# Two passes and two halves: the value matmuls of the second attention, and the order of two loads behind x

## What was changed

The value product of the second attention takes two passes in place of three. The high part of V of one head (64 columns) and its low part (64 columns) now stand side by side in one tile of weights (`E_VP[g][:, side, k, :]`), so that one matmul gives the product with both, in rows 0 to 63 and 64 to 127 of PSUM. This is done with the high and with the low part of the softmax, and the two row blocks have to be added afterwards. Each side has its own 256 columns of bank 2, so the bank now holds one half of a head, and is read for each half: by ACT twice (rows 0 to 63), and by DVE four times, twice to subtract ACT's result and twice to add rows 64 to 127. `half_side` changes so that both sides of a half stand in one iteration. The zeros of `E_VP` and their semaphore are gone.

Apart from that, the 13 `ada_pair` products, one in each of the steps 3 to 15 before, are two in step 2 and one in each of the steps 3 to 13 now; SP waits for `x` before it issues the gate's three loads; and `turn_second_gate` stands behind `side_by_side`, not in it.

```
-        E_VP = [[ar[:, o:o + 8 * P].rearrange("p (s k c) -> p s k c", s=2, k=4)
-                 for o in (8192 + 6144 * g + 5120, 20480 + 1024 * g)] for g in range(2)]
+        E_VP = [ar[:, o:o + 8 * P].rearrange("p (s k c) -> p s k c", s=2, k=4)
+                for o in (8192 + 5120, 8192 + 6144 + 5120)]
...
-        ADA_PAIRS = (0, 0, 0, 1, 1, 1, 1, 1, 1, 1, 1, 1, 1, 1, 1, 1)
+        ADA_PAIRS = (0, 0, 2, 1, 1, 1, 1, 1, 1, 1, 1, 1, 1, 1)
...
-                    if 0 <= s < 32 and s + 2 + late(s) + (s > 0 and s % 4 == 0) == w]
+                    if 0 <= s < 32 and s + 2 + late(s) + (s > 0 and s % 2 == 0) == w]
...
                     sp.wait_ge(s_split, SPL0["even_out"] + 1)
+                    sp.wait_ge(s_ld["x2"], 16)
                     for p in range(3):
...
-            side_by_side(3, TILE0["odd_in"], SPL0["odd_in"], lambda b, k: H[b][:, k, :], "n1", extra=turn_second_gate)
+            side_by_side(3, TILE0["odd_in"], SPL0["odd_in"], lambda b, k: H[b][:, k, :], "n1")
+            turn_second_gate()
...
-                if side == 0 and half % 2 == 0 and head >= 1:
-                    pe.wait_ge(bt["ylo"], head)
+                if side == 0 and half >= 1:
+                    pe.wait_ge(bt["ylo"], 2 * half)
                 pieces = (BANDED if g else GLOBAL)[half % 2]
                 for c, (k, q0, q1) in enumerate(pieces):
-                    for q, (a, b) in enumerate(PASSES):
-                        mm = pe.matmul(pb[:, 2, q0 * P:q1 * P], E_VP[g][a][:, side, k, :],
+                    o0 = 2 * P * side + (q0 - 2 * (half % 2)) * P
+                    for b in range(2):
+                        mm = pe.matmul(pb[:, 2, o0:o0 + (q1 - q0) * P], E_VP[g][:, side, k, :],
                                        E_PT[side][b][:, k, q0 * P:q1 * P],
...
-                    pe.wait_ge(bt["ylo"], k + 1)
+                    pe.wait_ge(bt["ylo"], 4 * k + 4)
...
-                    if s % 4 == 3:
-                        head = s // 4
-                        act.wait_ge(bt["o"], 2 * head + 2)
-                        act.activation(Y2[0][:, head, :], pb[:, 2, :], ACT.Copy).then_inc(bt["yhi"], 1)
+                    if s % 2 == 1:
+                        half, head = s // 2, s // 4
+                        act.wait_ge(bt["o"], half + 1)
+                        for side in range(2):
+                            act.activation(Y2[0][64 * side:64 * side + 64, head, 2 * P * (half % 2):2 * P * (half % 2) + 2 * P],
+                                           pb[0:64, 2, 2 * P * side:2 * P * side + 2 * P], ACT.Copy).then_inc(bt["yhi"], 1)
...
-                        dve.wait_ge(bt["yhi"], head + 1)
-                        dve.tensor_tensor(Y2[1][:, head, :], pb[:, 2, :], Y2[0][:, head, :].bitcast(F32),
-                                          ALU.subtract).then_inc(bt["ylo"], 1)
...
+                        dve.wait_ge(bt["yhi"], 2 * half + 2)
+                        for side in range(2):
+                            rows = slice(64 * side, 64 * side + 64)
+                            dve.tensor_tensor(nb[rows, 2, cols], pb[0:64, 2, 2 * P * side:2 * P * side + 2 * P],
+                                              Y2[0][rows, head, cols].bitcast(F32), ALU.subtract).then_inc(bt["y0"], 1)
+                        for side in range(2):
+                            rows = slice(64 * side, 64 * side + 64)
+                            dve.wait_ge(bt["y0"], 2 * half + side + 1)
+                            dve.tensor_tensor(Y2[1][rows, head, cols], pb[64:128, 2, 2 * P * side:2 * P * side + 2 * P],
+                                              nb[rows, 2, cols], ALU.add).then_inc(bt["ylo"], 1)
```

More of the change, by code:

```diff
@@ L347, in build @@
                                             "oln", "ors", "y", "yhi", "ylo", "dg", "oad", "c")}
-        bt = {n: sem("attn2_" + n) for n in ("s", "mx", "e", "sink", "r", "p", "t", "hi", "lo", "o", "yhi", "ylo")}
+        bt = {n: sem("attn2_" + n) for n in ("s", "mx", "e", "sink", "r", "p", "t", "hi", "lo", "o", "yhi", "y0", "ylo")}
         ct = {n: sem("attn3_" + n) for n in ("s", "mx", "e", "p", "t", "hi", "lo", "o", "yhi", "y0", "ylo", "qk_hi", "bm", "r")}
@@ L662, in group, with side_by_side @@
                 mm.then_inc(s_group, 1)
-            def side_by_side(many, tile_no, n, rhs, norm, halves=False, extra=None):
+            def side_by_side(many, tile_no, n, rhs, norm, halves=False):
                 def step(i, k, q):
@@ L1141, in values_b @@
                 pe.wait_ge(bt["lo"], 4 * half + 2 + side + 1)
-                if side == 0 and half % 2 == 0 and head >= 1:
-                    pe.wait_ge(bt["ylo"], head)
+                if side == 0 and half >= 1:
+                    pe.wait_ge(bt["ylo"], 2 * half)
                 pieces = (BANDED if g else GLOBAL)[half % 2]
                 for c, (k, q0, q1) in enumerate(pieces):
-                    for q, (a, b) in enumerate(PASSES):
-                        mm = pe.matmul(pb[:, 2, q0 * P:q1 * P], E_VP[g][a][:, side, k, :],
+                    o0 = 2 * P * side + (q0 - 2 * (half % 2)) * P
+                    for b in range(2):
+                        mm = pe.matmul(pb[:, 2, o0:o0 + (q1 - q0) * P], E_VP[g][:, side, k, :],
                                        E_PT[side][b][:, k, q0 * P:q1 * P],
-                                       start=(side == 0 and c == 0 and q == 0),
-                                       stop=(side == 1 and c == len(pieces) - 1 and q == 2))
+                                       start=(c == 0 and b == 0),
+                                       stop=(c == len(pieces) - 1 and b == 1))
                 if side == 1:
@@ L2254, in v_lo @@
                     cols = slice(64 * side, 64 * side + 64)
-                    dve.tensor_tensor(E_VP[i][1][:, side, :, cols],
+                    dve.tensor_tensor(E_VP[i][:, side, :, 64:128],
                                       pb[:, V_BANKS[i], :].rearrange("p (k c) -> p k c", k=4)[:, :, cols],
-                                      E_VP[i][0][:, side, :, cols].bitcast(F32), ALU.subtract).then_inc(s_vlo, 1)
+                                      E_VP[i][:, side, :, 0:64].bitcast(F32), ALU.subtract).then_inc(s_vlo, 1)
             wm = nb[:, 1, 0:3 * P]
@@ L2299, in _ @@
                 for s in half_side(w - 1):
-                    if s % 4 == 3:
-                        head = s // 4
-                        dve.wait_ge(bt["yhi"], head + 1)
-                        dve.tensor_tensor(Y2[1][:, head, :], pb[:, 2, :], Y2[0][:, head, :].bitcast(F32),
-                                          ALU.subtract).then_inc(bt["ylo"], 1)
+                    if s % 2 == 1:
+                        half, head = s // 2, s // 4
+                        cols = slice(2 * P * (half % 2), 2 * P * (half % 2) + 2 * P)
+                        dve.wait_ge(bt["yhi"], 2 * half + 2)
[8 more added lines that the diff above has]
+                                              nb[rows, 2, cols], ALU.add).then_inc(bt["ylo"], 1)
                 for v in pair_late(w):
```

9 lines of the change are left out of this document (1 added, 8 removed).

## The computation

```
qa, ka, va, qb, kb, vb = jnp.split(h @ w_in, cuts, axis=-1)     # 8 heads of 64 on 2 kv heads, twice
oa = global_gqa(qa, ka, va)              # p = softmax(q k / 8); o = p v, all 512 keys
ob = windowed_gqa_sink(qb, kb, vb, sink) # keys within 128 of the query, and a sink in the sum
return jnp.concatenate([oa, ob], axis=-1) @ w_out
```

## The kernel as it stood

| | before |
|---|---|
| median of 3 runs | 2475.33 us (2473.37 to 2478.08) |
| the profiled execution, its own time | 2472.61 us |
| its span | 2470.8 us |
| PE busy | 2428.3 us, 98% |
| DVE busy | 1096.2 us, 44% |
| ACT busy | 661.3 us, 27% |
| POOL busy | 1634.9 us, 66% |

### Its profile

The page is one execution under the profiler, slowest core; times in us unless marked ns, Lnnn a source line. Parts: engine busy times, 40 slices in busy tenths (PEclk is TensorE's granted clock), DMA queues, the critical chain, the costliest instruction groups (busy, mean ns, idle before and its releaser), DMA issues.

```text
span 2470.8 us, 32469 instructions
## 1 busy us (share of the span) xinstructions
PE 2428.3 (98%) x11590; PEld 1970.4 (80%) x11590; DVE 1096.2 (44%) x1488; ACT 661.3 (27%) x1265; POOL 1634.9 (66%) x1432
## 2 busy tenths in 40 slices
PE   7999999999999999999999999999999999999998
PEld 4886678888888887788888888888888788888886
DVE  4554644454334227775433323333326567433312
ACT  4264521112111005652111101111112564211100
POOL 3555946666666777546766777666777766666775
PEclk9999999999999999999999999999999999999999
DMA  7312543333333332103323333333333222323332
GB/s 270 116 60 99 184 170 102 94 95 97 98 93 100 105 102 89 34 10 104 101 93 97 99 109 96 100 95 94 104 109 107 88 80 69 94 93 101 94 102 85
DMA packets 68899, 248.95 MB, mean 101 GB/s; under 512 B 7376, under 2 KB 9936, under 8 KB 68048
## 3 DMA queue, kind: packets, MB, share of 16 engines
q1 hardware_dynamic: 63760, 232.81, 29.9%
q10 hardware_dynamic: 5056, 15.03, 1.7%
HBM read 245.72 MB, written 2.10 MB: 100 GB/s over the span
## 4 chain that ended last, share of the span: by engine, by line
PE 94%; DVE 2%; ACT 2%; DMA 1%; POOL 1%; issue 1%; DVEq 0%; ACTq 0%; POOLq 0%
PE pb L659 74%; PE pb L1282 4%; PE pb L1223 2%; PE pb L1147 2%; PE pb L974 1%; PE pb L1129 1%; PE pb L857 1%; DMA x<-xt 1%; PE pb L1113 1%; PE pb L668 1%; PE pb L1265 1%; PE pb L901 1%; PE pb L1252 1%; PE pb L1298 1%; PE pb L925 1%; ACT tb L1533 1%
## 5 line engine op out<-in xcount | busy, mean ns | idle before, releaser
L659 PE MATMUL pb<-ar,w_hi 128*128 128x512 f32 x5312 | 1641.4, 390 | 0.9 <-POOL w_lo L490 0.6
L659 PEld LDWEIGHTS pb<-ar,w_hi 128*128 128x128 f32 x5312 | 994.2, 188 | 217.0 <-issue 6.1
L659 PE MATMUL pb<-ar,w_lo 128*128 128x512 f32 x2656 | 1033.6, 389 | 0.0
L490 POOL TENSOR_TENSOR w_lo<-raw,w_hi 128x1024 fp32r<-128x1024 f32 x379 | 950.0, 2507 | 31.6
L659 PEld LDWEIGHTS pb<-ar,w_lo 128*128 128x128 f32 x2656 | 498.5, 188 | 104.3
L487 POOL TENSOR_TENSOR still<-still 128x1 f32<-128x1 f32 x392 | 81.8, 209 | 684.2 <-PE pb L659 541.0
L488 POOL TENSOR_SCALAR w_hi<-raw 128x1024 fp32r<-128x1024 f32 x379 | 404.5, 1067 | 0.0
L2211 DVE TENSOR_TENSOR tb<-pb,nb 128x512 f32<-128x512 f32 x88 | 60.8, 691 | 380.8 <-PE pb L659 380.8
L2217 DVE TENSOR_TENSOR ar<-tb,ar 128x512 f32 x88 | 156.2, 1775 | 90.9 <-ACT ar L1616 90.9
L2097 DVE SCALAR_TENSOR_TENSOR x<-pb,x 128x512 f32<-128x512 f32 x48 | 36.2, 756 | 345.8 <-PE pb L659 341.3
L1616 ACT ACTIVATE ar<-tb 128x512 f32 x88 | 55.7, 633 | 494.6 <-DVE tb L2214 494.6
(11 more groups left out here) (281 smaller groups left out, 2370.0 us busy)
## 6 DMA issues: line engine op xcount, KB each, us to landing
raw<-wstream SPq DMA_DIRECT2D x421, 512.0 KB, 3.6
raw<-wstream SPq DMA_DIRECT2D x4, 1024.0 KB, 10.8
x<-xt ACTq DMA_DIRECT2D x2, 2048.0 KB, 11.0
tb<-wstream SPq DMA_DIRECT2D x4, 1024.0 KB, 14.2
rt<-wstream SPq DMA_DIRECT2D x3, 1024.0 KB, 12.4
rt<-rope ACTq DMA_DIRECT2D x2, 1024.0 KB, 6.1
out<-x ACTq DMA_DIRECT2D x8, 256.0 KB, 2.2
rt<-nbias ACTq DMA_DIRECT2D x4, 384.0 KB, 3.8
```

Source lines behind the costliest of these rows:

```text
L490: pool.tensor_tensor(lo, src, hi.bitcast(F32), ALU.subtract).then_inc(s_split, 1)
L659: mm = pe.matmul(pb[:, bank, :], weights(a, n, t)[:, k * P:(k + 1) * P], rhs(b, k0 + k), start=(first and k == 0 and i == 0), stop=(last a ...
```

## Expected

PE was 94% of the chain, but DVE was to set the second attention's pace after the change. x's -2.7 and the second attention's +8.5 give +5.8 us, from 2475.3 to 2481.1 us; range 2473 to 2488.

## Timing with the edit

Change in run time: +0.35%.

The changed kernel takes 2482.46 us (median of 8 executions, 2481.03 to 2487.46) against 2473.86 us for the kernel before, measured beside it. The ratio is 1.0035, 95% interval 1.0026 to 1.0044: slower by 0.35%, 8.6 us. The forecast was 2481.1 us, slower by 5.8. The profiled execution took 2485.47 us of its own, with a span of 2482.5 us and a mean granted clock of 0.995; before's profiled one had 0.998. Within the eight executions the time follows this clock: 2487.46 us at 0.994, 2481.03 to 2482.73 us at 0.997.

What follows compares the result with a forecast made beforehand.

Steps and rivals of the forecast that it cites:

- The price of a half: Second attention: DVE's four output instructions for a half take 1.81 us, as read from the third attention.
- The rival that PE alone still sets the pace: Whole kernel: PE's 12.9 us and x's 2.7 us are both gained, giving 2459.7 us; chance 0.07.
- Global part: Second attention's global pairs: DVE's added output takes two iterations from 6.85 to 7.1 us; in all +1.5 us.
- the loop through PE: Global part: transposes, values, scores, then DVE's maximum and output, 6.9 us and four semaphores for two iterations.
- Windowed part: Second attention's windowed pairs: DVE's instructions laid behind each other take 47.7 us plus a 0.5 us wait; +7.7 us.
- The end: Behind the second attention's last reciprocal: values 2.0 us cheaper, waiting for half 13's output 1.3 us more; net -0.7 us.
- Second attention: Sum over the second attention: 1.5 + 7.7 - 0.7 = +8.5 us, with PE's 12.9 us turning into waits.
- x: Second load of x: alone in flight it lands sooner and PE's wait before the update goes; -2.7 us.
- under 8 us to landing: Sign named ahead for the second load of x: from issue to landing under 8 us, against 10.73 before.
- The modulation's pairs and `turn_second_gate`: Redealt pairs and moved turns are covered by other work: zero, at most -0.9 us for the pairs.
- POOL's zeros and ACT's two instructions for one: Second attention: the dropped zeros are not in the chain and ACT has time to spare; nothing for either.
- Bank 2 as the bound: Rival: windowed halves wait 0.5 us or more for bank 2 on top of DVE's pace; 2485 to 2490, chance 0.14.

Runs made afterwards that it cites:

- e4: The changed kernel without DVE's two adds of rows 64 to 127 for each half, so without the product with V's low part: 2467.48 us.
- e3: The changed kernel with the value pass over the softmax's low part issued twice, so PE has three passes again: 2490.18 us.
- e5: The changed kernel with 12 unread products on PE ahead of its wait for bank 2 in halves 10, 12 and 14: 2482.30 us.
- e6: The changed kernel with PE's values of a half issued one iteration later, behind the next pair's scores: 2484.65 us.
- e12: The changed kernel with ten unread products on PE ahead of the values of halves 7, 9, 11 and 13: 2482.58 us.
- e2: The kernel before with the change's later loads, modulation pairs and moved turn_second_gate, but the old attention: 2468.75 us.
- e9: The kernel before with only SP's wait for the second load of x ahead of the gate's loads: 2469.23 us.
- e1: The changed kernel with the modulation pairs, SP's wait and turn_second_gate put back, so the new attention alone: 2489.75 us.
- e10: The kernel before with only the modulation's pairs dealt out as in the changed kernel: 2473.72 us.
- e11: The kernel before with only turn_second_gate moved behind side_by_side: 2473.95 us.
- e7: The changed kernel with DVE's low parts of a pair ahead of the output of a half: 2492.75 us.

## Looking back

### Why the prediction was right, and where its sizes were wrong

The mechanism and the sign were right: 24 us of DVE work in a stage in which DVE had little to spare, for 12.9 us that PE got back as waits. The sum was less right than it looks. The change was forecast at +5.8 us and came at +8.6; 2481.1 lies nearer to 2482.46 because the median that it started from, 2475.33 us of three executions, came to 2473.86 with eight. Its terms:

- **The price of a half, 1.81 us:** measured 1.80 by the timeline, and e4 shows in the global part that a part of it comes off the time one for one. The rival that PE alone still sets the pace is out (2459.7 us forecast); that PE is of no account is out too, by e3.
- **Global part, +1.5:** measured +2.0 (55.36 us to the 16th reciprocal before, 57.33 after). The prediction saw the loop through PE come "close to the same number" and gave it no more; e3 shows that this loop is the bound, 7.28 us for two iterations, against 7.1 forecast. It goes through DVE as well, so that e4 shortens it too.
- **Windowed part, 40.48 to 48.2 us, +7.7:** measured 51.56, +11.1. This is the mis-sized term. At the full clock the reciprocals of e5, e6 and e12 stand 11.95 us apart for four pairs (forecast 12.0). Taking the two periods of the changed kernel with a fall at that (13.55 less 11.95, twice 1.6), its windowed part would be 48.4 us, which is the sum of the forecast. The rest, 3.2 us, is the granted clock, of which the prediction did not speak: it took PE's freed time as harmless. PE was to be busy 8.3 us of four windowed pairs; it was 11.46, and at the full clock 9.81 in e5, of which 1.5 are the added products.
- **The end, -0.7:** measured 19.72 us for 18.39, +1.3. e12, whose clock did not fall there, took 18.5 us: so nearly 1.2 us of the miss is the clock, and 0.8 is that the last halves do not give what was counted.
- **Second attention, +8.5:** in the trace +14.4 (128.6 less 114.2), of which the above puts 4.4 down to the clock, so about +10.0 at the full clock. Between kernels that differ in it alone, by the medians against each kernel's own before: the changed kernel's 8.6 plus the 4.8 of e2, 13.4 us. That a median execution then lost some 3 us to the clock is argued from these two, and no trace of such an execution is there.
- **x, -2.7:** PE's wait fell by 2.34 us, as forecast, but the median gained 4.9 (e9), though the interval holds 2.7 as well. The trace shows the wait of before without a fall of the clock; e1 and e10 show falls behind the same wait, which cost 1.6 and 2.9 us, and e11 a wait of 2.13 us without one. In the ten traces in which SP waits for x, PE waits 0.2 to 1.6 us and the 72 products take 16.62 to 16.66 us every time. That such falls in some executions of before make up the other 2 us is argued from those traces, from the mean clock (0.9971 in 28 executions of before, 0.9979 in 11 of e9, 0.0008 of 2474 us being 2.0 us) and from the spread (2470.05 to 2476.67 us before, 2468.17 to 2469.67 in e9), and not shown for a single execution of before. Of the signs named ahead, "under 8 us to landing" failed: with SP's wait the load takes 8.3 to 8.9 us, and 9.6 in e3.
- **The modulation's pairs and `turn_second_gate`, zero:** e10 and e11 agree, within 2 us. The other two terms at nothing, POOL's zeros and ACT's two instructions for one, were not run by themselves; DVE waits 0.25 us for ACT's output in three windowed halves.
- **Bank 2 as the bound:** PE does wait for it, 10.6 us in six times, but e6 shows that DVE's pace in the windowed part is the same wherever the values stand. The falls at 1071.76, 1085.31 and 1098.85 come with three of these waits, so what it costs there, it costs by the clock.

So the sum was near by luck as well: by the medians the attention cost 5 us more than its term and x gave 2 us more, two misses of opposite sign. The clock, which had no term, has a part in the first by the traces, and in the second as far as is argued above. e1 and e2 apart give +16.2 and -4.8, 11.4 us, and together the parts cost 8.6: they don't add up exactly. The difference is within e1's interval, and e1's clock (0.992 to 0.997) lies below the changed kernel's (0.994 to 0.997): in the traces e1's two more falls in the same attention are 2.7 us. Why it has more of them is not known.

Open: what decides whether and when the clock falls. The length of the idle time in front does not by itself: 2.05 us were followed by a fall in the changed kernel and not at 1082.42 in e5, and 1.5 us in e12 and e1 and not in the changed kernel. Behind 3.18 us in e7 it came 1.7 us after PE's new start, in the changed kernel just ahead of it. A finer release of bank 2, side by side, was not tried.

### What to carry to other kernels

Work that is taken off the busiest engine becomes waits when the second engine gets it with interest; lay the second engine's instructions behind each other with their start-to-start times, and look for a loop that goes through both. Then read the granted clock in the new waits, since an engine that idles in pieces can do its remaining work at half speed: in the trace that is 4.4 of the 5.9 us by which the second attention missed its forecast. A wait directly ahead of a long dense product can cost more than its length (1.6 and 2.9 us more in e1 and e10), and the best version here that leaves nothing out is one line that shortens such a wait (e9: 2469.23 us, faster than both kernels; e2, 2468.75, is not to be told from it), without the new attention.

### What the hardware showed that was not expected

PE's granted clock fell to 0.50 (1.2 GHz) in a stage in which PE was still busy 85% of four windowed pairs (11.46 of 13.55 us), for about 6 us at a time, and each fall set the stage back 1.6 us. The twelve value matmuls took 2.79 us for 1.59. The Trainium skill describes the pattern in "TensorE: Matmul & The Clock Gate", section "HAM oscillation — how this bites in real kernels": there the wait is one for a load, it returns in each round of a loop, and the clock falls again in each round. The trace agrees in its kind, with waits for DVE in place of a load (2.05 us ahead of falls at 1071.76, 1085.31 and 1098.85, one in each of three successive heads), though not at each such wait: in e5 one of the same length had none.
